# S5 input matrices: four time steps in one product, written into zeroed block diagonal tiles, copied out by ScalarE

**Profiler page.** The page is one execution under the profiler, slowest core; times in us unless marked ns, Lnnn a source line. Parts: engine busy times, 40 slices in busy tenths (PEclk is TensorE's granted clock), DMA queues, the critical chain, the costliest instruction groups (busy, mean ns, idle before and its releaser), DMA issues.

```text
span 1501.3 us, 25480 instructions
## 1 busy us (share of the span) xinstructions
PE 1461.2 (97%) x9910; PEld 1323.3 (88%) x9910; DVE 1040.6 (69%) x2711; ACT 451.1 (30%) x1152; POOL 484.9 (32%) x494
## 2 busy tenths in 40 slices
PE   9999999999999999989999999999999999999997
PEld 7888889888788999989998888997887889999997
DVE  4978997685766967888747649758847768664334
ACT  2124344643343022210011352444524421222001
POOL 0013822021220246655320147020213203476642
PEclk9999999999999999999999999999999999999999
DMA  9533423496476568444444334235944855455551
GB/s 256 166 97 113 143 85 113 130 286 211 129 229 191 169 184 202 142 140 141 141 141 155 126 112 143 91 107 151 314 158 129 260 164 169 155 169 169 169 169 58
DMA packets 294315, 239.39 MB, mean 159 GB/s; under 512 B 31950, under 2 KB 292926, under 8 KB 293966
## 3 DMA queue, kind: packets, MB, share of 16 engines
q1 hardware_dynamic: 209248, 197.49, 42.2%
q10 hardware_dynamic: 84948, 40.29, 10.1%
HBM read 216.90 MB, written 21.12 MB: 159 GB/s over the span
## 4 chain that ended last, share of the span: by engine, by line
PE 76%; DVE 17%; ACT 2%; ACTq 2%; issue 1%; POOL 0%; DMA 0%; DVEq 0%; POOLq 0%
PE psum L687 35%; PE psum L589 31%; PE psum L711 2%; ACT arena L1059 2%; PE psum L766 1%; DVE arena L1741 1%; PE psum L768 1%; DVE arena L1903 1%; DVE arena L1730 1%; PE psum L765 1%; DVE arena L1729 1%; PE psum L655 1%; DVE arena L1987 1%; DVE arena L1722 1%; PE psum L941 1%
## 5 line engine op out<-in xcount | busy, mean ns | idle before, releaser
L687 PE MATMUL psum<-arena 128*128 128x264 f32 x3072 | 700.4, 387 | 3.8 <-ACT arena L1059 3.8
L687 PEld LDWEIGHTS psum<-arena 128*128 128x128 f32 x3072 | 580.7, 190 | 110.2 <-ACT arena L1059 5.0
L589 PE MATMUL psum<-arena 128*128 128x132 f32 x4928 | 565.7, 276 | 12.1 <-DVE arena L1757 6.0
L589 PEld LDWEIGHTS psum<-arena 128*128 128x128 f32 x4928 | 561.7, 190 | 15.4 <-DVE arena L1757 7.4
L1059 ACT ACTIVATE arena<-psum 128x264 f32<-128x264 f32 (+15 forms) x516 | 194.4, 399 | 567.2 <-PE psum L589 242.6
L2355 POOL TENSOR_TENSOR arena<-arena 128x512 f32<-128x512 f32 x80 | 139.5, 1743 | 357.9 <-DVE arena L1755 357.9
L1059 ACT ACTIVATE arena<-arena 128x128 f32<-128x128 f32 (+2 forms) x297 | 107.1, 435 | 75.1 <-DVE arena L2294 28.6
L2357 POOL TENSOR_TENSOR arena<-arena 128x512 f32<-128x512 f32 x80 | 106.9, 1337 | 0.0
L2408 POOL PARTITION_BROADCAST arena<-arena x32 | 43.1, 1348 | 183.1 <-DMA arena<-sample_rows 79.3
L1755 DVE TENSOR_TENSOR arena<-arena 128x512 f32<-128x512 f32 x88 | 71.5, 812 | 43.4 <-PE psum L589 41.1
L1987 DVE SCALAR_TENSOR_TENSOR arena<-arena 128x128 f32<-128x128 f32 x256 | 84.1, 398 | 22.8 <-ACT arena L1059 20.2
(11 more groups left out here) (277 smaller groups left out, 1409.5 us busy)
## 6 DMA issues: line engine op xcount, KB each, us to landing
arena<-in_w_in SPq DMA_DIRECT2D x80, 1024.0 KB, 5.2
arena<-in_w_mlp_up SPq DMA_DIRECT2D x32, 1024.0 KB, 5.5
arena<-in_w_mlp_down SPq DMA_DIRECT2D x32, 1024.0 KB, 5.1
arena<-in_w_s_out SPq DMA_DIRECT2D x16, 1024.0 KB, 5.6
arena<-in_state_ret ACTq DMA_DIRECT2D x16, 512.0 KB, 7.1
out_new_ret_s<-arena ACTq DMA_DIRECT2D x16, 512.0 KB, 7.1
arena<-in_state_ssd ACTq DMA_DIRECT2D x16, 512.0 KB, 5.3
arena<-in_w_ret_out SPq DMA_DIRECT2D x8, 1024.0 KB, 5.2
```

The source lines that it names most:

```text
L589: mm = pe.matmul(product(i), left[:, k, :], right[:, k, :], start=opens and k == 0 and (single or i in OPENS_BANK), stop=closes and k == 3 ...
L687: mm = pe.matmul(banks[b % 4][:, 0:TOK], ring[:, c, k, (b % 2) * P:(b % 2) * P + P], rhs[:, k, :], start=(k == 0), stop=(k == 7))
```

**Starting point.**

| What | Value |
| --- | --- |
| Time, median of three runs | 1503.32 us |
| Profiled execution, its own time | 1503.1 us |
| Its span | 1501.3 us |
| TensorE busy | 1461.2 us (97%) |
| VectorE busy | 1040.6 us (69%) |
| ScalarE busy | 451.1 us (30%) |
| GpSimd busy | 484.9 us (32%) |
| Mean granted clock of TensorE | 0.994 |
| First product of a slice part (L1722, 128x128), layer 0, mean | 286 ns |
| The same line in the MLP, where GpSimd works beside it, mean | 850 ns |

**Task.**

```python
lam_dt = lam * jnp.exp(log_dt.astype(F32))[:, None]
a_bar = jnp.exp(lam_dt)
b_bar = ((a_bar - 1.0) / lam)[..., None] * lax.complex(b_re.astype(F32), b_im.astype(F32))
bu = jnp.einsum('blgc,gpc->blgp', uf.astype(jnp.complex64), b_bar)
a_seq = jnp.broadcast_to(a_bar, bu.shape)
_, h = lax.associative_scan(_linear_combine, (a_seq, bu), axis=1)
```

**Modification.** A slice's four time steps are formed in four products of 128x512 in place of sixteen of 128x128. The sums and differences are written straight to their own half of the block diagonal (64 partitions each, four writes for a slice in place of eight double ones), into a tile that is zeroed once. The mask is then not needed, and ScalarE copies the transposes out of PSUM, at set places of its order. In the MLP the slices follow each other every three chunks instead of every four.

```diff
@@ -1000,8 +1000,8 @@
                                 s5_vectors()
                             elif n == 10:
                                 c_and_states()
-                            elif n in (15, 19, 23, 27):
-                                s5_input_matrices((15, 19, 23, 27).index(n))
+                            elif n in (15, 18, 21, 24):
+                                s5_input_matrices((n - 15) // 3)
 
                     for n in range(MLP_CHUNKS):
...
@@ -1157,8 +1157,16 @@
                         else:
                             is_drained(copy(cs_kept, bank("cs")[:, 0:24 * CB].rearrange("p (k n) -> p k n", k=CB)), "cs")
 
+                    def keep_slice(sl):
+                        for ri in range(2):
+                            for i in range(2):
+                                nm = f"G{4 * sl + 2 * ri + i}"
+                                filled(act, nm)
+                                m0 = 8 * sl + 4 * i
+                                is_drained(copy(gw[:, ri, m0:m0 + 4, :].rearrange("p j c -> p (j c)"), bank(nm)[:, :]), nm)
+
                     return (load_vectors, load_s5, load_c, load_states, load_rest, keep_vectors, step_sizes,
-                            keep_s5_vectors, sines, keep_c_and_states)
...
@@ -1186,6 +1194,8 @@
                     def in_x0(b):
                         if with_prep and b == 3:
                             with_prep[9]()
+                        elif with_prep and b in (5, 7):
+                            with_prep[10]((b - 5) // 2)
                         conv_tanh("x0", b)
 
                     new0 = TAPS - 1 + SEQ + TAPS - 1
@@ -1196,6 +1206,8 @@
                         return copy(tailc[:, k, :], ps[:, SEQ - (TAPS - 1):TOK])
 
                     def in_x1(b):
+                        if with_prep and b in (1, 3):
+                            with_prep[10](2 + b // 2)
                         if b >= 4:
                             for i in (2 * b - 8, 2 * b - 7):
...
@@ -1506,6 +1518,9 @@
                             sines()
                         elif n == 10:
                             keep_c_and_states()
+                        elif n == 15:
+                            act.wait_ge(s["st_out"], 32)
+                            keep_slice(0)
 
                     def squared_relu(q):
...
@@ -1515,14 +1530,16 @@
                         nc.scalar.activation(both, both, ACT.Square).then_inc(s["hid_ready"], 1)
 
                     for n in range(UP_CHUNKS):
-                        if n > 0 and n != 10:
+                        if n > 0 and n not in (10, 15):
                             squared_relu(n - 1)
                         at_chunk(n)
-                        if n == 10:
+                        if n in (10, 15):
                             squared_relu(n - 1)
                         keep_first(GROUP[lyr, "mlp", n], O_HID + PAIR * n)
                     squared_relu(UP_CHUNKS - 1)
                     for j in range(DN_CHUNKS // RING):
+                        if prep_next and j < 3:
+                            prep_next[10](j + 1)
                         keep_first(GROUP[lyr, "mlp", UP_CHUNKS + RING * j], O_DNT)
                         layer_wait(act, lyr, "dn_added", j + 1)
...
@@ -1712,37 +1729,40 @@
                         cmul(bb[:, 0, :, :], bb[:, 1, :, :], pairwise(qfac[:, 0, :], PAIRS), pairwise(qfac[:, 1, :], PAIRS),
                              braw[:, 0, :, :], braw[:, 1, :, :], [btmp[:, i, :, :] for i in range(4)])
 
-                    def slice_part(sl, r):
-                        if sl > 0 and r == 0:
+                    def clear_blocks():
+
+                        chain.step(V.memset(bd, 0.0))
+
+                    def slice_products(sl):
+
+                        lo, hi = 8 * sl, 8 * sl + 8
+                        shape = [P, 8, LIFT, 16]
+                        tmp = [btmp[:, i, :, :].rearrange("p (m r) c -> p m r c", r=LIFT) for i in range(4)]
+                        ar, ai = (pwr[:, LIFT - 1::-1, ri, lo:hi].rearrange("p r m -> p m r")[:, :, :, None].to_broadcast(shape)
+                                  for ri in range(2))
+                        br, bi = (bb[:, ri, lo:hi, None, :].to_broadcast(shape) for ri in range(2))
+                        chain.step(V.tensor_tensor(tmp[0], ar, br, ALU.mult))
+                        chain.step(V.tensor_tensor(tmp[1], ai, bi, ALU.mult))
+                        chain.step(V.tensor_tensor(tmp[2], ar, bi, ALU.mult))
+                        chain.step(V.tensor_tensor(tmp[3], ai, br, ALU.mult))
+                        chain.wait()
+
+                    def slice_blocks(sl):
+
+                        if sl > 0:
                             filled(dve, f"G{4 * sl - 1}")
-                        e_ = LIFT - 1 - r
-                        tmp = [btmp[:, i, 8 * (r % 2):8 * (r % 2) + 8, :] for i in range(4)]
-                        lo, hi = 8 * sl, 8 * sl + 8
-                        ar, ai = pairwise(pwr[:, e_, 0, lo:hi], 8), pairwise(pwr[:, e_, 1, lo:hi], 8)
-                        chain.step(V.tensor_tensor(tmp[0], ar, bb[:, 0, lo:hi, :], ALU.mult))
-                        chain.step(V.tensor_tensor(tmp[1], ai, bb[:, 1, lo:hi, :], ALU.mult))
-                        chain.step(V.tensor_tensor(tmp[2], ar, bb[:, 1, lo:hi, :], ALU.mult))
-                        chain.step(V.tensor_tensor(tmp[3], ai, bb[:, 0, lo:hi, :], ALU.mult))
-                        chain.wait()
-                        tb_ = [x[:, :, None, :].to_broadcast([P, 8, 2, 16]) for x in tmp]
                         out = bd.rearrange("p i m (r g c) -> p i m r g c", r=LIFT, g=2)
-                        chain.step(V.tensor_tensor(out[:, 0, :, r, :, :], tb_[0], tb_[1], ALU.subtract))
-                        ins = V.tensor_tensor(out[:, 1, :, r, :, :], tb_[2], tb_[3], ALU.add)
-                        if r == LIFT - 1:
-                            ins.then_inc(s["bd_ready"], 1)
-                        else:
-                            chain.step(ins)
-
-                    def keep_slice(sl):
-                        for ri in range(2):
-                            for i in range(2):
-                                nm = f"G{4 * sl + 2 * ri + i}"
-                                filled(dve, nm)
-                                is_drained(V.tensor_tensor(gw[:, ri, 8 * sl + 4 * i:8 * sl + 4 * i + 4, :],
-                                                           bank(nm)[:, :].rearrange("p (j c) -> p j c", j=4),
-                                                           s5mask[:, None, :].to_broadcast([P, 4, P]), ALU.mult), nm)
-
-                    return exponents, halve_conv, angles, powers, input_factors, slice_part, keep_slice
+                        for g2 in range(2):
+                            hv = slice(64 * g2, 64 * g2 + 64)
+                            tmp = [btmp[hv, i, :, :].rearrange("p (m r) c -> p m r c", r=LIFT) for i in range(4)]
+                            chain.step(V.tensor_tensor(out[hv, 0, :, :, g2, :], tmp[0], tmp[1], ALU.subtract))
+                            ins = V.tensor_tensor(out[hv, 1, :, :, g2, :], tmp[2], tmp[3], ALU.add)
+                            if g2 == 0:
+                                chain.step(ins)
+                        ins.then_inc(s["bd_ready"], 1)
+                        dve.wait_ge(s["bd_ready"], sl + 1)
+
+                    return exponents, halve_conv, angles, powers, input_factors, clear_blocks, slice_products, slice_blocks
 
                 def weight_sums(key):
...
@@ -1859,9 +1879,8 @@
 
                     if first:
                         for sl in range(4):
-                            for r in range(LIFT):
-                                slice_part(sl, r)
-                            keep_slice(sl)
+                            slice_products(sl)
+                            slice_blocks(sl)
 
                     drained(dve, "cs")
...
@@ -2254,31 +2273,22 @@
                             square_root_free_scale()
                         if not following:
                             return
-                        exponents, halve_conv, angles, powers, input_factors, slice_part, keep_slice = following
+                        exponents, halve_conv, angles, powers, input_factors, clear_blocks, slice_products, slice_blocks = following
                         if n == 3:
                             exponents()
                         elif n == 5:
                             halve_conv()
+                            clear_blocks()
                         elif n == 6:
                             angles()
                         elif 7 <= n < 11:
                             powers(n - 7)
                         elif n == 11:
                             input_factors()
-                        elif n in (12, 13):
-                            slice_part(0, 2 * n - 24)
-                            slice_part(0, 2 * n - 23)
-                        elif n in (15, 19, 23, 27):
-                            if n == 15:
```

(24 more changed lines are left out.)

**Predicted.** TensorE, busy 97% of the span, was taken to bound the kernel. Layer 0's slices 2.6, the MLP's waits 7.8 and the clock 2.5 us sum to 12.9 us, a little likely lost in later waits: 1491 us, range 1485 to 1498.5.

**After the run.** Faster: a run takes 0.95% less time than it did.

The changed kernel takes 1489.14 us (median of three runs, 1487.35 to 1489.64) against 1503.32 us: a ratio of 0.9905, 95% interval 0.9891 to 0.9919, that is 14.2 us less. The profiled execution took 1489.14 us.

What follows compares the result with a forecast made beforehand.

Steps and rivals of the forecast that it cites:

- TensorE sets the time, and the change can only give back its waits: Whole kernel: TensorE is busy 97% of the span; only its waits for the S5 preparation, 13.5 us together, can come back.
- Layer 0's slices give 2.6 us: Layer 0's units x0 and x1: TensorE's first wait shrinks from 2.1 to 1.1 us, three others vanish, saving 2.6 us.
- The convolutions gain no more: Convolutions: no further gain, as their tanh sit at fixed places of ScalarE's order.
- In the MLP 2 of the 9.8 us of waits stay: Layer 0's MLP, preparing layer 1: 2 of TensorE's 9.8 us of waits stay, so 7.8 us are saved.
- 850 ns for a small product beside GpSimd: Layer 0's MLP: a small VectorE product takes 850 ns beside GpSimd against 286 ns alone; fewer operations meet fewer delays.
- 2.5 us of clock come back with a shorter wait: MLP, after the 3.8 us wait: granted clock 0.50, then 0.85, lost 1.8 + 0.75 = 2.5 us, expected back.
- The evictions leave VectorE: Four masked evictions of 684 ns per slice move from VectorE to ScalarE, which is 30% busy and can take them.
- The way to a slower kernel: 512-wide products take 2 us each beside GpSimd, copies delay ScalarE's folds, waits stay plus 2 us: 1505 us; slower 0.03.

**Why the prediction was right, point by point.**

The main cause: a slice of the S5 matrices now takes 8 operations of VectorE that read two SBUF tiles in place of 24, and in layer 0's MLP each of these that meets a GpSimd operation takes about 1.0 to 1.8 us (0.28 to 0.69 alone), a 128x128 one at most 0.4 us less than a 128x512 one. Their durations in that MLP add up to 37.5 us in place of 54.8, with 15 held up in place of 22. The shorter list lets the weight sums, folds and blocks be ready when TensorE comes to them: its waits for VectorE in that MLP fell from 9.8 to 3.5 us and the MLP from 216.7 to 207.7 us. Step by step on the chip: only the new places, nothing measurable (1502.8 us); products and writes apart and four writes in place of eight, 8.2 us less (1494.6); four products in place of sixteen, 4.5 us less (1490.1); evictions moved to ScalarE, 1.0 us less (1489.1), a step that the ranges of the runs do not resolve. By the ratios to the kernel before, timed again beside each run, the four steps are 0.6, 8.6, 3.5 and 1.7 us. Of the 8.2 us, the number of writes by itself was 4.8 us where it was undone with four products and the evictions on VectorE (1494.9 against 1490.1 us; by the ratios 3.8 us); how the other part divides between the order of the operations and an interplay with the 16 products was not taken apart. The number of meetings alone does not decide: with only the new places 14 were held up and nothing was gained; the 6.0 us of waits for weight sums went, but six of the 14 stood right ahead of one slice's transposes, for which TensorE now waited 4.6 us.

- **TensorE sets the time, and the change can only give back its waits.** Right. The gain of 12.6 us in the two places of the preparation is put down to vanished waits, what they cost beyond their length, and the clock behind them. TensorE's own work stayed: 9910 matmuls before and after.
- **Layer 0's slices give 2.6 us: the first wait shrinks from 2.1 to 1.1 us, three others vanish.** Right in kind, too small: 3.6 us by TensorE's instants. The first wait shrank to 0.73 us, since a slice took 5.2 us and not 5.5 (starts are 0.61 us apart while the durations of 0.69 us overlap), and a slice's period fell from 9.65 to 8.90 us though the wait in it was only 0.53: a wait costs a little more than its own length.
- **The convolutions gain no more.** Right: VectorE was done with the slices 9.3 us earlier, and its idle time until ScalarE's first tanh of the convolutions grew from 9.5 to 18.6 us.
- **In the MLP 2 of the 9.8 us of waits stay.** The reason given, that fewer operations meet fewer delays beside GpSimd, held in kind: with sixteen products put back the kernel took 1493.1 us, and eight writes in place of four cost 3.8 to 4.8 us. The price that it went by, 850 ns for a small product beside GpSimd, is a mean of nine that met an operation (1.0 to 1.4 us) and seven that did not (0.28). The term was mis-sized: 3.5 us stayed, 3.1 of them ahead of one fold, and the 2 had been worked out from no row. The first slice's four products fell into GpSimd's six operations in a row and took 1.42 to 1.80 us each in place of 0.69. When GpSimd's token sums of that moment were moved two chunks later, three of the four products took 0.68 us, the wait vanished and the kernel took 1485.1 us.
- **2.5 us of clock come back with a shorter wait.** What the fall had cost was sized right: the 48 matmuls after the wait for the fold took 8.13 us before, and 5.59 us where GpSimd's sums were moved and no wait was left. That a shorter wait brings it back is the step that did not hold. The wait that stayed (3.1 us) still had the granted clock at 1.2 GHz (0.50 of full speed) behind it, and the 48 matmuls took 7.08 us, so 1.05 us came back. Even this is luck of the execution as far as is known: with the evictions put back they took 8.56 us behind a wait of the same 3.1 us, and with only the places moved 7.35 us behind one of 3.8 us. With 6.3 us of waits this makes 7.4 of the MLP's 9.0 us; the other 1.6 us most likely go with the waits that vanished, as each costs more than its length (in layer 0 one of 0.53 us cost 0.75), and were not taken apart further.
- **The evictions leave VectorE.** True, but worth little: put back, the kernel took 1490.1 us, 1.0 us more (and with sixteen products 1494.6 against 1493.1 us). In the profiled executions the MLP was 2.8 us longer with them, of which 1.1 us are waits and 1.5 us the clock behind a wait of the same length. They read PSUM, ran beside GpSimd at 0.62 us each, and lengthen the list by 2.5 us per slice at a place where it has room.
- **The way to a slower kernel: 512-wide products of 2 us beside GpSimd, and copies in ScalarE's order that delay its folds.** The first half came nearly true (1.8 us), but four of them replace sixteen that pay 1.4 us each when they meet. The second did not come: no wait of TensorE in the MLP ends on ScalarE.

In sum 12.9 us were forecast for these places and 12.6 came. That they lie so close is in part luck, as the errors of the terms offset each other: layer 0 gave 1.0 us more than its term, the MLP's waits 1.5 less and the clock 1.5 less, and 1.6 us came that the sum did not have. The profile's further 1.4 us of span are the clock's level at the start (1.6 us lost) and behind a wait in layer 1 (2.3 us gained), and 0.7 us in pieces; the first two differ between executions that run the same instructions there.

**What to carry to other kernels.**

Where VectorE and GpSimd both work from SBUF, count VectorE's operations with two SBUF inputs that fall beside GpSimd's, not their elements: merging four into one (3.5 to 4.5 us) was worth more than moving 2.5 us of PSUM reads per slice to an idle engine (1.0 to 1.7 us). Look in the timeline for the stretch where GpSimd has the most operations in a row, and keep VectorE's work for the critical engine out of it; moving four GpSimd operations by two chunks gave 4.0 us with no work removed. A wait of the bound engine costs more than its length where the clock falls behind it, and how much more differed from execution to execution here, so a forecast should carry it as a range.

**What the runs showed of the hardware.**

Beside GpSimd an operation of VectorE with two SBUF inputs took 1.37 us at 128x128 (0.29 alone), 1.51 us at 128x256 (0.42), 1.77 us at 64x512 (0.69) and 1.80 us at 128x512 (0.69): four times the size cost 0.4 us more. As long as both engines had operations left, wide ones went one for one with GpSimd's; of the 128x128 ones some slipped between two GpSimd operations at 0.28 us. An operation of VectorE with one input in PSUM and one in SBUF was not held up at all (676 to 694 ns for 32 of them, 12 wholly beside GpSimd). GpSimd is slowed as well: its second weight sum took 1.30 us beside VectorE's evictions and 1.73 us beside VectorE's own weight sums. The granted clock of TensorE fell to 0.50 behind waits of 3.1 to 4.6 us in this MLP, in every run that had one, and not behind waits of 1.8 to 2.5 us there; but in layer 1 it fell behind one of 1.86 us in the run with the evictions put back, and not behind one of 2.31 us in the run with eight writes. What a fall cost did not follow the wait: the 48 matmuls behind the wait for the fold took 7.08, 8.49 and 8.56 us after 3.1 us, 7.35 and 8.13 us after 3.8 us, and 7.28 and 8.07 us after 4.05 us, against 5.59 us at the higher level.
